# VectorE's order of work in the mixers and the output projections of a two-layer hybrid decoder

## What was changed

The scan's second norm factor ("ssdn") goes ahead of tile 8, and the transposed scan with its low half ("ssdT") ahead of tile 10, in the output projection of layer 0. In both mixers tiles 1 to 7 move one projection up and to the end of their step, behind "dec_cb" and "y"; both halves of the short convolution's work and their splits move, and "attnorm" goes ahead of the second split. The sums of the tiles move with them, "modfin" goes behind its step, and in the channel mixer of layer 0 each sum is made one step later. The tiles also change place in the stream of weights.

```diff
--- before.py
+++ after.py
@@ -94,21 +94,21 @@
     0: [("dt_sp", 0), ("conv", 0)], 1: [("conv_out", 0), ("conv", 1)], 2: [("conv_out", 1), ("cum_sub", 0), ("conv", 2)],
     3: [("conv_out", 2), ("conv", 3)], 4: [("conv_out", 3), ("tile", 0)],
     5: [("tok_out", 0)],
-    6: [("exp", 0), ("pd", 0)],
-    7: [("pt_out", 0), ("exp", 1), ("dec_exp", 0), ("pd", 1), ("tile", 1), ("dec_cb", 0)],
-    8: [("pt_out", 1), ("pv_out", 0), ("exp", 2), ("pd", 2), ("tile", 2)],
-    9: [("pt_out", 2), ("pv_out", 1), ("exp", 3), ("pd", 3), ("tile", 3), ("y", 0)],
-    10: [("pt_out", 3), ("pv_out", 2), ("exp", 4), ("dec_exp", 1), ("pd", 4), ("tile", 4), ("dec_cb", 1)],
-    11: [("pt_out", 4), ("pv_out", 3), ("exp", 5), ("pd", 5), ("tile", 5)],
-    12: [("pt_out", 5), ("pv_out", 4), ("exp", 6), ("pd", 6), ("tile", 6), ("y", 1)],
-    13: [("pt_out", 6), ("pv_out", 5), ("exp", 7), ("pd", 7), ("tile", 7)],
-    14: [("pt_out", 7), ("pv_out", 6), ("sconv", 0)],
-    15: [("pv_out", 7), ("att_ss", 0), ("sconv_split", 0), ("sconv", 1)],
-    16: [("sconv_split", 1), ("attnorm", 0)],
+    6: [("exp", 0), ("pd", 0), ("tile", 1)],
+    7: [("pt_out", 0), ("exp", 1), ("dec_exp", 0), ("pd", 1), ("dec_cb", 0), ("tile", 2)],
+    8: [("pt_out", 1), ("pv_out", 0), ("exp", 2), ("pd", 2), ("tile", 3)],
+    9: [("pt_out", 2), ("pv_out", 1), ("exp", 3), ("pd", 3), ("y", 0), ("tile", 4)],
+    10: [("pt_out", 3), ("pv_out", 2), ("exp", 4), ("dec_exp", 1), ("pd", 4), ("dec_cb", 1), ("tile", 5)],
+    11: [("pt_out", 4), ("pv_out", 3), ("exp", 5), ("pd", 5), ("tile", 6)],
+    12: [("pt_out", 5), ("pv_out", 4), ("exp", 6), ("pd", 6), ("y", 1), ("tile", 7)],
+    13: [("pt_out", 6), ("pv_out", 5), ("exp", 7), ("pd", 7), ("sconv", 0)],
+    14: [("pt_out", 7), ("pv_out", 6), ("sconv_split", 0)],
+    15: [("pv_out", 7), ("att_ss", 0), ("sconv", 1)],
+    16: [("attnorm", 0), ("sconv_split", 1)],
     17: [("zy", 0), ("attmix", 0), ("ssdnorm", 0)],
 }
 
-WITHIN = {0: [("tile", 8), ("ssdn", 0)], 1: [("tile", 9)], 2: [("tile", 10)], 3: [("tile", 11)]}
+WITHIN = {0: [("ssdn", 0), ("tile", 8)], 1: [("tile", 9)], 2: [("ssdT", 0), ("tile", 10)], 3: [("tile", 11)]}
 
 
 
@@ -117,7 +117,7 @@
          "mix1": [(1, i) for i in range(15, 24)]}
 LATE = TILES["mix0"][8:]
 
-SUM_AT = [7, 9, 10, 11, 12, 13, 14, 15, 16]
+SUM_AT = [6, 8, 9, 10, 11, 12, 13, 14, 16]
 LATE_SUM_AT = [2, 3, 4, 4]
 
 FINS = {(0, 0): (0, 8), (0, 1): (8, 16), (0, 2): (16, 20), (0, 3): (20, 24),
@@ -175,14 +175,12 @@
             if l == 0 and i == 0:
                 s.append(("lam", 0, 0))
             s.extend(("modcol",) + tiles[m] for m, at in enumerate(SUM_AT) if at == i and (l or m < 8))
-            if i == SUM_AT[-1]:
+            steps(BEHIND.get(i, []))
+            if i == SUM_AT[8 if l else 7]:
                 s.append(("modfin", l, 1))
-            steps(BEHIND.get(i, []))
             if l and i == 14:
                 steps([("tile", 8)])
         for n in range(len(WOUT_ORDER)):
-            if n == 3:
-                s.append(("ssdT", l, 0))
             if n == 5:
                 s.append(("grow", l, 0))
             s.append(("wout", l, n))
@@ -212,7 +210,7 @@
                         split(l)
                     done = 3 * q + ("up", "gate", "down").index(step[0])
 
-                    if summed < made and done >= 5 * summed // 3 + 2:
+                    if summed < made and done >= min(5 * summed // 3 + 3, 3 * NQ - 1):
                         s.append(("modcol",) + tiles[summed])
                         summed += 1
                         if tiles[summed - 1] == (0, NMOD - 1):
```

## The program it belongs to

```python
def reference(x, c, w_mod, b_mod, ...):
    c_act = jax.nn.silu(c)
    for i in range(DEPTH):
        mod = c_act @ w_mod[i] + b_mod[i]
        shift_m, scale_m, gate_m, shift_f, scale_f, gate_f = [m[:, None, :] for m in jnp.split(mod, 6, axis=-1)]
        h = rms_norm(x, norm_mix_pre[i]) * (1.0 + scale_m) + shift_m
        y = hybrid_mixer(h, ...)
        x = x + gate_m * rms_norm(y, norm_mix_post[i])
        h = rms_norm(x, norm_ffn_pre[i]) * (1.0 + scale_f) + shift_f
        y = swiglu(h, ...) if i % 2 == 0 else moe_swiglu(h, ...)   # layer 0, layer 1
        x = x + gate_f * rms_norm(y, norm_ffn_post[i])
    return x

def hybrid_mixer(h, layer_idx, w_in, w_out, ...):
    q, k, v, z, xbc, dt, gate_b, gate_c, u = jnp.split(h @ w_in, IN_SPLITS, axis=-1)
    ...
    attn = diff_attention(q, k, v, lam)
    attn = (rms_norm(attn, attn_subln) * (1.0 - lam_init)).reshape(b, s, GROUP_WIDTH)
    xbc = jax.nn.silu(causal_depthwise_conv(xbc, conv_w) + conv_b)
    ...
    ys = ssd_chunked_scan(xh, dt, a, bm, cm)
    ys = (ys + d_skip.astype(f32)[:, None] * xh).reshape(b, s, GROUP_WIDTH)
    ssd = gated_group_rmsnorm(ys, z, ssd_norm_g, SSD_GROUPS).astype(h.dtype)
    sconv = gate_b * causal_depthwise_conv(gate_c * u, sconv_w)
    return jnp.concatenate([attn, ssd, sconv], axis=-1) @ w_out
```

## Baseline

| what | value |
|---|---|
| median of 3 runs | 1883.56 us (1880.21 to 1887.18) |
| the profiled execution | 1881.89 us |
| its span | 1879.9 us |
| TensorE (PE) busy | 93% |
| VectorE (DVE) busy | 79% |
| ScalarE (ACT) busy | 59% |
| HBM over the span | 292 GB/s |
| input projections and mixer of layer 0 | about 57 to 216 us |
| output projection of layer 0 | about 216 to 260 us |
| channel mixer of layer 0 | about 275 to 485 us |
| mixer and output projection of layer 1 | about 505 to 690 us |
| routing and experts | about 700 us to the end |

### One profiled run, no edit

The page is one execution under the profiler, slowest core; times in us unless marked ns, Lnnn a source line. Parts: engine busy times, 40 slices in busy tenths (PEclk is TensorE's granted clock), DMA queues, the critical chain, the costliest instruction groups (busy, mean ns, idle before and its releaser), DMA issues.

```text
span 1879.9 us, 24937 instructions
## 1 busy us (share of the span) xinstructions
PE 1743.2 (93%) x8953; PEld 1473.0 (78%) x8953; DVE 1483.6 (79%) x1435; ACT 1103.3 (59%) x971; POOL 93.3 (5%) x102
## 2 busy tenths in 40 slices
PE   5999869999899885999999999999999999999994
PEld 5988759899788774887887888878878788788883
DVE  4886867888787844888888888888888888888884
ACT  1543522434454433677677686686776767777672
POOL 0000100000000010000100101001001010010101
PEclk9898979999899885999999999999999999999997
DMA  9445647878455641999999999999999999999993
GB/s 311 148 136 179 222 137 246 273 265 291 136 179 180 221 138 67 350 386 355 369 381 350 380 362 354 396 348 372 366 363 386 354 364 385 353 378 362 353 394 119
DMA packets 289668, 550.28 MB, mean 293 GB/s; under 512 B 13366, under 2 KB 113992, under 8 KB 289608
## 3 DMA queue, kind: packets, MB, share of 16 engines
q1 hardware_dynamic: 281328, 533.76, 80.3%
q0 software_dynamic: 3888, 14.16, 2.3%
q10 hardware_dynamic: 4392, 1.57, 0.4%
HBM read 540.55 MB, written 8.91 MB: 292 GB/s over the span
## 4 chain that ended last, share of the span: by engine, by line
PE 52%; issue 39%; DVE 4%; ACT 2%; POOL 1%; ACTq 1%; POOLq 1%; DMA 1%; DVEq 0%
PE ps L1480 17%; PE ps L1481 16%; PE ps L1482 16%; DVE lo_ring L1409 3%; PE ps L1790 1%; ACT stage_hi L940 1%; POOL rstd L684 1%; POOL rstd L675 0%; PE ps L1727 0%; DVE m_act L1415 0%; ACTq L759 0%; DVE a_lo L1419 0%; POOLq L683 0%; ACTq L752 0%; DMA xg<-tokens,xidx 0%
## 5 line engine op out<-in xcount | busy, mean ns | idle before, releaser
L1409 DVE TENSOR_TENSOR lo_ring<-weight_ring,stage_hi 128x2048 fp32r<-128x2048 f32 x378 | 849.3, 2287 | 110.4 <-ACT stage_hi L940 110.2
L940 ACT CAST stage_hi<-weight_ring 128x2048 fp32r<-128x2048 f32 x378 | 705.2, 1912 | 106.4 <-DMA weight_ring<-in_moe_w_dram 99.9
L1480 PE MATMUL ps<-stage_hi,xe_hi 128*128 128x512 f32 x1008 | 406.1, 403 | 8.7 <-DVE lo_ring L1409 8.7
L1481 PE MATMUL ps<-lo_ring,xe_hi 128*128 128x512 f32 x1008 | 397.5, 394 | 0.0
L1482 PE MATMUL ps<-stage_hi,xe_lo 128*128 128x512 f32 x1008 | 396.3, 393 | 0.0
L1049 DVE TENSOR_TENSOR lo_ring<-weight_ring,stage_hi 128x2048 fp32r<-128x2048 f32 x81 | 185.1, 2292 | 80.0 <-ACT stage_hi L797 73.1
L1480 PE MATMUL ps<-h_hi,stage_hi 128*128 128x256 f32 x800 | 237.4, 297 | 8.0 <-DVE h_lo L1012 7.8
L797 ACT CAST stage_hi<-weight_ring 128x2048 fp32r<-128x2048 f32 x81 | 153.7, 1905 | 139.3 <-DMA weight_ring<-in_w_in_dram 62.9
L1481 PE MATMUL ps<-h_lo,stage_hi 128*128 128x256 f32 x800 | 233.0, 291 | 0.0
L1482 PE MATMUL ps<-h_hi,lo_ring 128*128 128x256 f32 x800 | 232.7, 291 | 0.0
L1480 PEld LDWEIGHTS ps<-stage_hi,xe_hi 128*128 128x128 f32 x1008 | 189.9, 188 | 54.6 <-DVE lo_ring L1409 13.0
(11 more groups left out here) (292 smaller groups left out, 1705.9 us busy)
## 6 DMA issues: line engine op xcount, KB each, us to landing
weight_ring<-in_moe_w_dram SPq DMA_DIRECT2D x378, 1024.0 KB, 5.3
weight_ring<-in_w_mod_dram SPq DMA_DIRECT2D x48, 1024.0 KB, 7.8
weight_ring<-in_w_in_dram SPq DMA_DIRECT2D x36, 1024.0 KB, 5.5
weight_ring<-in_ffn_w_dram SPq DMA_DIRECT2D x33, 1024.0 KB, 6.5
weight_ring<-in_w_out_dram SPq DMA_DIRECT2D x12, 1024.0 KB, 5.1
moe_rows<-y_e POOLq DMA_DIRECT2D x10, 512.0 KB, 8.1
moe_rows<-y_moe POOLq DMA_DIRECT2D x3, 512.0 KB, 3.9
x_tok<-in_x_dram SPq DMA_DIRECT2D x1, 1024.0 KB, 10.4
```

Source lines behind the costliest of these rows:

```text
L940: nc.scalar.copy(jst_hi[i % JSTAGES][:], ring[:, n % RING, :]).then_inc(hi_ready, 1)
L1409: nc.vector.tensor_tensor(ring_lo[:, n % RING, :], ring[:, n % RING, :], raw(jst_hi[i % JSTAGES][:]), ALU.subtract).then_inc(lo_ready, 1)
L1480: mm(dst, lh, rh, start=start, stop=False)
L1481: mm(dst, lh, rl, start=False, stop=False)
```

## Measured

The edit saved 0.6% of the run time.

The kernel after takes 1872.85 us (median of 4 runs, 1868.37 to 1873.43), the kernel before 1884.39 us (4 runs). The medians differ by 11.5 us; the ratio is 0.994, with a 95% interval of 0.9918 to 0.9962, so 0.6% less.

A forecast was written before the change was run, and what follows sets the result against it. TensorE was taken to work nearly without a break in the touched stretches, the end moving only by waits removed: 4.9 + 1.9 + 1.5 + 3.7 - 2 = 10 us, from 1883.6 to 1873.6 us, range 1865 to 1881.

The forecast's parts named there:

- 1.9 and 4.9 us for the two waits: Both mixers, TensorE's waits for attention's normalised rows: 1.9 us of 3.3 gained in layer 0, 4.9 of 5.8 in layer 1.
- a lower clock: Where TensorE is denser, a lower granted clock might take back some gain; counted within the 2 us taken back.
- worth about 0: Layer 0's output projection: the 7.3 us wait for the scan's low half only moves from fifth to sixth projection, gaining about 0.
- The scan ahead of the tile: Mixers: y and the decay product go ahead of the tile, so two waits at L1604, 2.3 us, go: 1.5 us gained.
- The later sums: Layer 0's channel mixer: summing each tile one step later removes most of ten waits, 4.4 us: 3.7 us gained.
- The 2 us taken back: Mixers: projection 6 gets a new tile, delaying the next scores about 2.5 us; with possible clock loss, 2 us is subtracted.

## Looking back

### Why the prediction was right

Forecast were 1873.6 us, 10 us less; measured were 1872.85 us, 11.5 us less. The sum held, though two of its terms were wrong, in opposite directions; that they partly cancelled is luck.

**Main cause: in the mixers VectorE has less in front of attention's normalised rows.** With the mixers' new order alone the kernel took 1875.75 us, 6.6 us less (ratio 0.9965, 0.9951 to 0.9979), over half of the whole. TensorE's waits for those rows fell there from 3.3 to 0.7 us in layer 0 and from 5.8 to 2.6 us in layer 1. With only the rows put ahead of a low-half split and of the modulation's finish the kernel took 3.4 us less (0.9982, 0.9972 to 0.9992), and the wait in layer 0 was 2.1 us. The rest of the mixers' gain is left for the tiles and the first half of the short convolution, which moved up, and in layer 0 for the modulation's finish, two projections earlier; this part is a difference and was not timed by itself. The forecast had taken 1.9 and 4.9 us for the two waits, 6.8 together; after the whole change they are 2.6 and 3.2 us shorter, 5.8 together. Layer 1's share is uncertain: in kernels in which its order was untouched, the wait for the rows was 2.6 to 5.8 us. Together with the wait for a tile's sum ahead of it, it was 5.1 to 7.0 us in those, and 2.6 us with the new order.

The clock gave little: from 56 us to layer 1's gated product TensorE's idle time fell from 55.8 to 44.0 us, 11.8 of the 13.3 us between the two profiled executions, and its busy time by only 1.6 us. Nor did a denser TensorE bring a lower clock, as the forecast had feared: the mean was 0.94 before and 0.95 after.

**The wrong step: the output projection of layer 0 "worth about 0".** The forecast said that the last modulation tile, which VectorE can't finish earlier, holds the sixth projection and with it the end, so that the 7.3 us wait for the scan's low half only moves. The move was seen: after the change TensorE waits 3.4 us for the low half and 2.3 us for the last tile. But the end there, the product of the output with its gate, was held by something else: the refill of a ring slot with weights for the channel mixer. That slot was reloaded only when the fifth projection had freed it, at 252.9 us. ScalarE had to round it (from 258.25) ahead of copying the gate row (260.07), which TensorE had ready at 255.5, and VectorE had to make its low half (260.19, 2.3 us) ahead of the gated product, which started at 263.0. An earlier low half of the scan ends the fifth projection earlier (at 250.4 us with the output projection's order alone) and so starts this chain earlier. With the output projection's order alone the kernel took 3.6 us less (ratio 0.9981, 0.9969 to 0.9993). With only that slot's rounding and low half moved behind the next norm, the scan's low half and the last tile untouched, it also took 3.6 us less (0.9981, 0.9972 to 0.9991), and the gated product followed the fifth projection after 6.7 us in place of 10.1. The Trainium skill, "PSUM — Partial Sum Buffer", section "Engine vs sequencer instructions", has ScalarE's and VectorE's queues as strictly first in, first out; by that rule the copy can't pass the rounding, and the trace agrees: the copy starts 4.5 us after its input was ready.

**The scan ahead of the tile, 1.5 us forecast: nothing.** Its two waits (2.3 us) went, but with that order alone the time was unchanged (1.0002, 0.9992 to 1.0012), since the waits for the probabilities grew from 10.5 to 13.1 us over both layers.

**The later sums, 3.7 us forecast: right.** Summing each tile one step later, alone, gave 3.4 us (0.9982, 0.9973 to 0.9992); with them the channel mixer of layer 0 became 2.7 us shorter at a granted clock of 1.00. It was right in size, less so in its reason: ten waits of 4.4 us became four of 3.1 us, three of them new, for VectorE's low halves.

**The 2 us taken back for the tile that projection 6 got: the delay came, its price stays open.** VectorE starts the scores of projection 7 at 114.75 us in place of 111.98, 2.8 us later, where the forecast said 2.5. With the mixers alone the waits for the probabilities were 14.2 us over both layers, before 10.5; but with only the scan ahead of the tile they were 13.1 us already. So whatever this costs is in the 6.6 us, and no run timed it alone. The forecast for the mixers as a whole, 1.9 + 4.9 + 1.5 - 2 = 6.3 us, met the 6.6 us with one term at nothing and two others off.

The parts alone sum to 13.6 us (6.6, 3.6, 3.4) and the whole gave 11.5 us, with an interval of about 7 to 15 us; the runs do not tell whether they hinder each other. The forecast's two errors, 3.6 us too few for the output projection and 1.5 us too many for the scan, partly cancelled.

### What to carry to other kernels

When a wait in the middle of a stage is shortened, ask what the end of the stage waits for, on every engine: here it was a buffer that the earlier work frees, reloaded, then rounded on ScalarE ahead of the small copy that the end needs and split on VectorE ahead of the product itself. Put work for a distant consumer behind the small step that an engine is waiting for, and let a small reduction follow its producer with a step of room. Taking away one wait can be worth nothing when the same engine waits for the same source soon after: here 2.3 us of waits went and the next ones grew by 2.6 us. And before a wait in one trace is put down to a change, look at the same wait in kernels that leave its stage alone; here it ranged from 2.6 to 5.8 us.

### What the runs showed of the hardware

TensorE's granted clock fell behind some pauses and not behind others of the same length. Behind the 5.8 us wait in layer 1 of the kernel before it was 0.50 of full speed, the lower of its two levels, 1.2 GHz, and then mixed (length, busy time, matmuls, granted clock, DMA share, GB/s):

```profile
657.00:661.00 4.00, 3.59 (x13) 0.50 0.35 144
661.00:665.00 4.00, 4.00 (x17) 0.85 0.00 0
```

The wait of 3.3 us in layer 0 left it at 1.00 in the kernel before, from 212 us on:

```profile
212.00:216.00 4.00, 2.77 (x16) 1.00 0.60 239
216.00:220.00 4.00, 4.00 (x19) 1.00 0.00 0
```

The same wait, again 3.3 us, in the kernel with only the scan ahead of the tile:

```profile
212.00:216.00 4.00, 4.00 (x15) 0.50 0.20 83
216.00:220.00 4.00, 4.00 (x16) 0.84 0.00 0
```

Nor was a shorter one safe: behind 2.1 us at the same place, with only attention's rows put ahead of the split, the clock was 0.70 and then 0.87, from 208 to 216 us.

The Trainium skill, "TensorE: Matmul & The Clock Gate", section "What's actually happening", says that the gate follows how busy TensorE has recently been; the falls behind waits agree with that, and the wait that left the clock at 1.00 shows that the length of one pause doesn't decide it here. One such fall costs about 2.6 us (an estimate from 0.50 and 0.84 over 8 us), if TensorE is what holds the stage. That is one reason why stages of single executions differ and the parts had to be timed over several runs: layer 1's mixer and output projection, between the two last gated products, took 209.6, 211.1, 212.5 and 213.3 us in four kernels with the same order there (later sums alone, before, output projection alone, refill moved).
